# Token tiles ahead of the squares, y's sums behind uc, and a turn inside merge's last step

## The diff under test

At the head the first two tiles are made and the second piece is split ahead of all squares, and later squares and makes change places. In the middle y_sum(0) moves behind uc's two steps, the conv of the last channels comes ahead of it on VectorE, both parts of ua come ahead of ub, and x_turn 7, the y turns and y_products 3 move with them. The first turn of h2 goes between the two pieces of merge's last step. The products themselves are unchanged.

```
@@ plan(): the head
-    then(("x_make", 0), ("split", 0), ("x_square", 0), ("x_make", 1), ("v_half", (v[0], 0)), ("x_square", 1),
-         ("v_half", (v[1], 0)), ("split", 1), ("x_make", 2), ("v_half", (v[0], 1)), ("x_sum", 0), ("drain", v[0]),
-         ("x_square", 2), ("x_make", 3), ("v_half", (v[1], 1)), ("x_sum", 1), ("drain", v[1]), ("x_square", 3),
-         ("v_half", (v[2], 0)), ("v_half", (v[2], 1)), ("x_sum", 2), ("drain", v[2]), ("v_half", (v[3], 0)),
-         ("v_half", (v[3], 1)), ("x_sum", 3), ("split", k01_p), ("own", (qq, 0)), ("drain", v[3]), ("rows", 0),
-         ("bias_rows", 0))
+    then(("x_make", 0), ("split", 0), ("x_make", 1), ("split", 1), ("v_half", (v[0], 0)), ("x_square", 0),
+         ("v_half", (v[1], 0)), ("x_make", 2), ("v_half", (v[0], 1)), ("x_sum", 0), ("drain", v[0]), ("x_square", 1),
+         ("v_half", (v[1], 1)), ("v_half", (v[2], 0)), ("x_sum", 1), ("drain", v[1]), ("x_make", 3),
+         ("v_half", (v[2], 1)), ("x_square", 2), ("v_half", (v[3], 0)), ("x_sum", 2), ("drain", v[2]),
+         ("x_square", 3), ("v_half", (v[3], 1)), ("x_sum", 3), ("split", k01_p), ("own", (qq, 0)), ("drain", v[3]),
+         ("rows", 0), ("bias_rows", 0))
@@ plan(): the middle
-         ("drain", xs[6]), ("conv", xs[6]), ("silu", 8), ("x_half", (xs[7], 1)), ("drain", xs[7]), ("y_sum", 0))
+         ("drain", xs[6]), ("conv", xs[6]), ("silu", 8), ("x_half", (xs[7], 1)), ("drain", xs[7]))
     own(uc, 0, ("x_turn", 6), ("conv", xs[7]), ("silu", 9))
-    own(uc, 1, ("y_turn", 0))
+    own(uc, 1, ("y_sum", 0))
+    own(ua, 0, ("x_turn", 7))
     drain(uc)
-    own(ua, 0)
+    own(ua, 1, ("y_turn", 0), ("y_products", 3), ("y_sum", 1))
     used = rows("w_out", W_ROW["ub"], 0, (0, 2, 1, 3))
     ub = [tile("ub", j, used) for j in range(2)]
-    own(ub[0], 0, ("x_turn", 7))
-    own(ub[1], 0, ("y_products", 3), ("y_sum", 1))
-    own(ua, 1, ("y_turn", 1), ("y_norm", 0))
+    own(ub[0], 0, ("y_turn", 1), ("y_norm", 0))
     drain(ua)
+    own(ub[1], 0)
     own(ub[0], 1)
     drain(ub[0])
     own(ub[1], 1, ("m_turn", 0))
@@ TensorE's program
+            def x2_turn(k):
+                pe.wait_ge(*tile_read("merge", k))
+                pe.wait_ge(m_copied, k + 1)
+                for q in range(2):
+                    c0 = 256 * k + P * q
+                    m = pe.transpose(mx[:, 5 - k, P * q:P * q + P], x_own[:, c0:c0 + P], ident[:, :])
+                m.then_inc(x2_turned, 1)
...
                 for x, n in enumerate(mine):
+                    if x and (c, part) == (tile_of("merge", 1), 1):
+                        x2_turn(0)
...
-                elif kind == "h2":
-                    pe.wait_ge(*tile_read("merge", k))
-                    ...
-                    m.then_inc(x2_turned, 1)
+                elif kind == "h2" and k:
+                    x2_turn(k)
```

## The computation

```
def reference(x, ...):                        # one layer, d_model 1024, 512 tokens, float32
    h = rms_norm(x, norm_mix_w)
    qa, ka, va, z, xbc, dt_raw, qs, ks_, vs, gate_logits = split_cols(h @ w_in)
    oa = swa_sink_attention(qa, ka, va, sinks, rel_bias)
    ob = ssd_mixer(z, xbc, dt_raw, ...)       # causal conv, silu, chunked scan, times silu(z), grouped rms_norm
    oc = stick_breaking_attention(qs, ks_, vs)
    ua, ub, uc = oa @ wo[:a_end], ob @ wo[a_end:b_end], oc @ wo[b_end:]
    merged = gates_0 * ua + gates_1 * ub + gates_2 * uc
    x = x + merged @ w_merge
    h = rms_norm(x, norm_ffn_w)
    x = x + square(relu(h @ w_ff1)) @ w_ff2
    return rms_norm(x, final_norm_w)
```

## The kernel as it stood

| what | before |
|---|---|
| time, median of 3 | 285.45 us (284.64 to 285.47) |
| profiled execution: its time, its span | 285.93 us, 284.2 us |
| spans of the 8 cores | 280.2 to 284.2 us |
| busy share PE, DVE, ACT, POOL | 91%, 45%, 31%, 6% |
| main DMA queue, share of 16 engines | 87.6% |
| chain that ended last | PE 61%, issue 28%, DMA 3%, DVE 3%, ACT 2% |

### One profiled run, no edit

The page is one execution under the profiler, slowest core; times in us unless marked ns, Lnnn a source line. Parts: engine busy times, 40 slices in busy tenths (PEclk is TensorE's granted clock), DMA queues, the critical chain, the costliest instruction groups (busy, mean ns, idle before and its releaser), DMA issues.

```text
span 284.2 us, 3605 instructions; the slowest of 8 cores (280.2 to 284.2 us)
## 1 busy us (share of the span) xinstructions
PE 259.3 (91%) x1449; PEld 156.6 (55%) x1449; DVE 128.2 (45%) x229; ACT 86.7 (31%) x124; POOL 16.9 (6%) x40
## 2 busy tenths in 40 slices
PE   0479999999999999999999999999899999999871
PEld 0358756376558666568858887735463333333220
DVE  0796544133635977455867686093721000100002
ACT  1554443104584966554252422020110001000001
POOL 2000154000010104000000000000100000000000
PEclk9999999999999999999999999999999999999997
DMA  6999964999998766799999985689999999999971
GB/s 136 302 334 326 334 226 104 269 296 317 347 322 296 289 223 250 286 309 327 348 325 303 354 309 204 249 300 319 291 322 336 341 334 341 327 344 331 352 268 37
DMA packets 13751, 82.63 MB, mean 291 GB/s; under 512 B 1544, under 2 KB 2856, under 8 KB 4520
## 3 DMA queue, kind: packets, MB, share of 16 engines
q1 hardware_dynamic: 13656, 82.28, 87.6%
q10 hardware_dynamic: 80, 0.13, 0.1%
HBM read 81.75 MB, written 0.66 MB: 290 GB/s over the span
## 4 chain that ended last, share of the span: by engine, by line
PE 61%; issue 28%; DMA 3%; DVE 3%; ACT 2%; POOL 1%; SPq 0%; POOLq 0%; ACTq 0%
PE pj L1200 26%; PE pj L1188 13%; PE pj L1271 7%; DMA raw<-head 3%; PE pj L1216 2%; PE mx L1415 2%; PE mx L1424 1%; PE mx L1188 1%; PE mx L1344 1%; DVE xsT L825 1%; PE mx L1374 1%; PE mx L1356 1%; PE mx L1296 1%; PE mx L1406 1%; POOL stat L614 1%
## 5 line engine op out<-in xcount | busy, mean ns | idle before, releaser
L1200 PE MATMUL pj<-hH,w_hi 128*128 128x512 f32 x112 | 45.1, 403 | 0.0
L1200 PE MATMUL pj<-hH,w_lo 128*128 128x512 f32 x112 | 43.8, 391 | 0.0
L1200 PE MATMUL pj<-hL,w_hi 128*128 128x512 f32 x112 | 43.6, 390 | 0.0
L1188 PE MATMUL pj<-raw,hown 128*64 128x512 f32 x160 | 36.5, 598 | 0.0
L1188 PE MATMUL mx<-raw,fT 128*64 128x512 f32 x128 | 29.3, 598 | 2.6 <-DMA raw<-weights 2.6
L846 DVE TENSOR_TENSOR w_lo<-raw,w_hi 128x1024 fp32r<-128x1024 f32 x22 | 26.3, 1232 | 10.5 <-ACT w_hi L678 10.5
L1188 PE MATMUL pj<-raw,h2T 128*64 128x512 f32 x128 | 28.5, 595 | 0.6 <-issue 0.6
L825 DVE SCALAR_TENSOR_TENSOR xsT<-tok,cols,xsT 128x509 f32<-128x509 f32 (+2 forms) x30 | 22.5, 751 | 9.3 <-ACT xsT L664 8.5
L1200 PEld LDWEIGHTS pj<-hH,w_hi 128*128 128x128 f32 x112 | 21.0, 188 | 7.5 <-issue 3.6
L678 ACT ACTIVATE w_hi<-raw 128x1024 fp32r<-128x1024 f32 x22 | 22.1, 1049 | 5.2 <-DMA raw<-weights 3.4
L1200 PEld LDWEIGHTS pj<-hH,w_lo 128*128 128x128 f32 x112 | 21.0, 188 | 4.6
(11 more groups left out here) (252 smaller groups left out, 312.7 us busy)
## 6 DMA issues: line engine op xcount, KB each, us to landing
raw<-weights SPq DMA_DIRECT2D x72, 1024.0 KB, 15.5
xin<-head SPq DMA_DIRECT2D x4, 512.0 KB, 11.6
raw<-head SPq DMA_DIRECT2D x4, 512.0 KB, 10.5
raw<-weights SPq DMA_DIRECT2D x2, 512.0 KB, 31.4
rel_rows<-frow SPq DMA_DIRECT2D x1, 384.0 KB
tbias<-rel_rows SPq DMA_DIRECT2D x2, 128.0 KB, 8.3
x_own<-x_own SPq DMA_DIRECT2D x2, 128.0 KB, 8.8
wrow<-final_norm_w SPq DMA_DIRECT2D x2, 128.0 KB, 8.9
```

The source lines that it names most:

```text
L1188: m = pe.matmul(dst[OWN * h:OWN * h + OWN, first:first + cols.stop - cols.start], tokens(k), w, start=begins, stop=ends, skip_group_check= ...
L1200: m = pe.matmul(dst, w[:, kk, cols], h[:, kk, :], start=kk == 0 and x == 0, stop=kk == KT - 1 and x == 2)
```

## Forecast, written ahead of the run

The slowest core was taken to end by its weights: TensorE 2.6 + 1.6 - 0.3 = 3.9 us less, DMA 3.1 - 0.3 = 2.8 us less; the smaller gave 285.45 - 2.8 = 282.65, say 282.7 us, range 281.2 to 284.8.

## Timing with the edit

Change in run time: -0.85%.

The changed kernel takes 283.06 us (median of 8 runs, 282.12 to 284.06) beside 285.43 us for the kernel before on the same chip: ratio 0.9915, interval 0.9892 to 0.9939, so 2.4 us less. The profiled execution has a span of 281.5 us, on core 2; the eight cores lie between 277.7 and 281.5 us, where they lay between 280.2 and 284.2 us.

A forecast was written before the change was run, and what follows sets the result against it.

The forecast's parts named there:

- one weight piece goes out earlier: Weight loads before 186 us: the buffer at 192 takes uc's first piece, 1.05 MB goes out in idle time, up to 3.1 us gained.
- all later pieces: Weight stream behind uc's first piece: each piece takes a buffer free one place earlier and lands up to 3.1 us earlier.
- The forecast's other way: Tail and head: shared memory makes the early megabyte useless, squares put the last sum over 1 us late; 286.5 us, slower 0.05.
- The idle time: DMA engines of the slowest core from 170 to 190 us: only 0.57 and 0.69 busy, as pieces wait for buffers.
- TensorE's gaps: Before ub's two parts and ff1's first: three of four issue gaps go, about 1.6 us off TensorE's path.
- it has to be so for the weights' gain to count: TensorE's path: losing about 1.6 us of issue gaps was held necessary for the earlier weights to shorten the time.
- The head: Start of the kernel: the second tile's 1.5 us wait goes, but the last sum comes at 38.4 us, 0.3 us later.
- The rule of the sum: Slowest core's end: of 3.9 us less by TensorE and 2.8 us less by DMA, the smaller one holds.

## Review

### Why the prediction was right, and what it missed

The time was forecast at 282.7 us and is 283.06 us; the forecast loss was 2.8 us, the measured one 2.4 us.

**Main cause, as forecast: one weight piece goes out earlier.** Which buffer a weight piece gets is worked out from the list of steps. The forecast said that moving y_sum behind uc's steps lets the buffer at 192 hold a piece of uc, that all later pieces then move one buffer forward, and that a megabyte is loaded in time in which the DMA engines stood idle. With that one limit put back and every other line of the change in place, the kernel took 286.72 us beside 286.36 us: ratio 1.0012 (0.9998 to 1.0026), no gain. With y_sum moved for the buffer's sake alone it took 284.93 us, ratio 0.9945. By 190 us a core had loaded 55.6 MB instead of 54.5. The size was read rightly too: a piece is 1.05 MB, and 1.1 MB more were loaded. Only "all later pieces" went too far. By the two lists of steps, the 21 pieces 32 to 52 (counted from 0) get a buffer that comes free one place earlier. Behind them, for the last 22 pieces, buffers come free at the same step as before, give or take one. There the lead lasts only as long as the DMA engines stay full, and they are: share 1.00 from 204 to 260 us, before and after.

**The forecast's other way did not come.** By it the early megabyte would only push out the transfers of the tail, and bring nothing. From 204 to 260 us the cores moved 342 GB/s in the mean after the change, 337 GB/s before.

**The idle time was placed a little late.** The forecast named 170 to 190 us, by two windows of one core. On core 1 the hole that was filled lay at 168 to 172 us (share 0.21 before, 0.96 after). In the mean of the cores the share of 160 to 170 us rose from 0.79 to 0.96 and that of 170 to 180 us from 0.62 to 0.73, while that of 180 to 190 us did not rise (0.82 and 0.80). The holes behind 176 and 184 us stayed (176 to 180 us: 0.52 and 0.52; 184 to 188 us: 0.69 and 0.63): one more piece fills one of them. The sum didn't depend on which.

**TensorE's gaps: the size was right, "it has to be so for the weights' gain to count" was wrong.** The forecast took 1.6 us of TensorE's gaps for which the profile shows no wait ("issue") off its path, and held this needed. The gaps went (2.1 us before, 0.5 us after, though one new wait of 0.5 us came). Without the buffer they brought nothing: the tail's new order alone gave ratio 1.0007, and the waits for weights grew from 1.8 to 3.2 us in the mean. And they weren't needed: with the old order of TensorE, the buffer, and the stop in the loads moved two pieces on, the ratio was 0.9915 as well, and the waits for weights were down to 0.1 us.

**What the forecast did not see: a second hole.** It held that everything behind the early megabyte lands earlier. That isn't so by itself. In the stream of weights stands a load of x_own (the core's own rows of x) that waits until TensorE has done y_products 3 (small products behind the window), and everything behind it in the issuing engine waits too. In the kernel before, what was queued lasted through this stop of 9.3 to 10.4 us (share 1.00 from 198 to 204 us). With y_sum moved for the buffer alone it did not: the stop was about as long, 9.8 to 10.7 us, the share there fell to 0.82, and of 1.1 MB lead 0.5 MB was left at 260 us. With the buffer kept and the load of x_own issued two pieces later, the share there was 1.00, the lead at 260 us 1.0 MB, and the time 283.65 us beside 286.22 us, ratio 0.9915. So closing this hole is enough for the full gain. The whole change closes it in another way: y_products 3 stands ahead of ub. With the buffer and this order, and the old head, the stop is 8.1 to 8.7 us long, the share there full and the lead 0.8 MB. That this is what the tail's new order brings is argued from the bytes and not shown by times: that kernel's ratio is 0.9922 (0.9895 to 0.9949), the buffer alone has 0.9945 (0.9919 to 0.9970), the whole change 0.9915 (0.9892 to 0.9939), and the intervals overlap. How the last 0.3% of the changed kernel divides between the queue and TensorE's gaps stays open. In any case the forecast took for granted that the lead lasts to the end. That it did is in part luck: by itself the buffer's gain was cut by a third, and the moves that keep the lead were in the change, but not in the forecast's reasoning about the loads.

**The head: right.** The forecast gave 0.3 us against the change, since the last tile's squares stand behind a drain. The sum that waited for nothing now waits 1.3 us for them, the 1.5 us wait for the second tile is gone but for 0.5 us at the last tile, and the new head alone gave ratio 1.0010 (0.9987 to 1.0032). From the first product to the last sums of the head it took 27.8 us instead of 27.4 in the mean of eight cores, so about 0.4 us.

**The rule of the sum, the smaller of the two gains: right in kind.** By the forecast TensorE alone could have lost 3.9 us, the weights 2.8; 2.4 us were lost, and six of eight cores of the changed kernel still wait for weights at the end (0.2 to 2.1 us), so there the weights set the end, as the rule has it. The difference of 0.4 us lies inside the interval (1.7 to 3.1 us less) and was not followed up.

The Trainium skill, page "Perfetto Trace Analysis", section "Optimization Strategy", says that a gap repeating on the engine that should be saturated can mean that there isn't enough on-chip memory for the next tile. The traces agree: at the holes SyncE waits for buffers (26.6 us in three waits on one core before), and one more buffer closed the first of them. The page "HBM Reference" of the Trainium skill, section "Specifications (TRN2)", gives about 358 GB/s as the share of one core. The traces lie a little under it: from 204 to 240 and from 240 to 260 us, with a DMA share of 1, the cores moved 331 to 346 GB/s in the mean of each run, though one core showed 379 GB/s over 4 us.

### What to carry to other kernels

When a change moves a step in a plan from which buffers are worked out, work out the buffers too: here the place of one step of VectorE in the list decided which buffer a weight piece could use and so when it could be loaded, and without that the kernel gained nothing (ratio 1.0012). Where the loads set the end, look in the stretches before for holes in the DMA share and add up bytes by time: a lead shows, and so does the place where it is lost. A small load that waits for an engine also holds up the loads that its issuing engine has behind it (here for about 10 us); put it where the queue is long enough, or after the pieces that can already go.

### What the runs showed of the hardware

Equal programs on the eight cores don't stream alike. In one execution of the kernel before, from 180 to 190 us, the cores moved 267 to 335 GB/s, and their spans differ by 4 us, though each core runs the same products. So one core's window is a poor measure of a hole: core 7 had a share of 0.96 from 160 to 170 us where the mean of the cores was 0.79.
